# Transposes of the third and fifth pair's probabilities moved ahead of the values of two pairs on TensorE

## The diff under test

In the program of PE, `probs_q(2)` and `scores_q(5)` move from behind `values_q(0)` to ahead of it, and ahead of the wait for `fill_done`; `probs_q(4)` and `scores_q(7)` move from behind `values_q(2)` to ahead of it. Nothing else is changed on any engine.

```diff
--- before.py
+++ after.py
@@ -2713,15 +2713,15 @@
             scores_q(3)
             probs_q(1)
             scores_q(4)
+            probs_q(2)
+            scores_q(5)
             pe.wait_ge(fill_done, 8)
             values_q(0, nat)
-            probs_q(2)
-            scores_q(5)
             probs_q(3)
             scores_q(6)
-            values_q(2, nat)
             probs_q(4)
             scores_q(7)
+            values_q(2, nat)
             probs_q(5)
 
             def last_pairs(at):
```

## The computation

```python
def axial_gqa_attention(h, w_qkv, q_gain, k_gain, w_o):   # 16 heads of 64, 4 key/value heads
    qkv = h @ w_qkv
    ...
    q = apply_axial_rope(rmsnorm(q, q_gain), cos, sin) * (HEAD_DIM ** -0.5)
    k = apply_axial_rope(rmsnorm(k, k_gain), cos, sin)
    ...
    def attend_block(q_blk):                              # 128 queries
        scores = jnp.einsum('bkgqd,bksd->bkgqs', q_blk, kt).astype(jnp.float32)
        p = jax.nn.softmax(scores, axis=-1).astype(vt.dtype)
        return jnp.einsum('bkgqs,bksd->bkgqd', p, vt)
    ...
    return o @ w_o
```

## Where the time went without the edit

| | |
|---|---|
| median of 3 runs | 1288.31 us (1288.27 to 1288.72) |
| profiled execution, its time | 1287.72 us |
| profiled execution, its span | 1285.9 us |
| mean granted clock of TensorE | 0.999 |
| instructions | 17502 |
| read from HBM | 232.58 MB, 182 GB/s over the span |

### Its profile

The page is one execution under the profiler, slowest core; times in us unless marked ns, Lnnn a source line. Parts: engine busy times, 40 slices in busy tenths (PEclk is TensorE's granted clock), DMA queues, the critical chain, the costliest instruction groups (busy, mean ns, idle before and its releaser), DMA issues.

```text
span 1285.9 us, 17502 instructions
## 1 busy us (share of the span) xinstructions
PE 1274.2 (99%) x6921; PEld 1089.0 (85%) x6921; DVE 922.4 (72%) x1008; ACT 698.8 (54%) x849; POOL 129.8 (10%) x160
## 2 busy tenths in 40 slices
PE   9999999999999999999999999999999999999997
PEld 6878888888888888888886898888888888988886
DVE  5987765557677865566888785787778665777776
ACT  5664444445754444444658464566666563566564
POOL 3101100001241100000135110000001100000000
PEclk9999999999999999999999999999999999999999
DMA  9823655555643565555641543555557443455540
GB/s 352 307 99 129 211 197 196 188 185 198 223 144 106 211 228 185 185 190 192 253 173 66 199 161 145 199 188 183 188 193 262 173 162 113 162 194 196 192 168 33
DMA packets 36336, 235.57 MB, mean 183 GB/s; under 512 B 4248, under 2 KB 4624, under 8 KB 10288
## 3 DMA queue, kind: packets, MB, share of 16 engines
q1 hardware_dynamic: 30528, 217.07, 46.9%
q0 software_dynamic: 4736, 15.85, 3.7%
q10 hardware_dynamic: 1008, 1.77, 0.4%
HBM read 232.58 MB, written 2.10 MB: 182 GB/s over the span
## 4 chain that ended last, share of the span: by engine, by line
PE 94%; DVE 3%; ACT 1%; POOL 1%; issue 1%; DMA 0%; DVEq 0%; POOLq 0%; ACTq 0%
PE ps L2244 24%; PE ps L2238 12%; PE ps L2274 7%; PE ps L2275 7%; PE ps L2276 7%; PE ps L2073 4%; PE ps L2075 4%; PE ps L2074 4%; PE ps L2129 2%; PE ps L2130 2%; PE ps L2131 2%; PE ps L2041 2%; PE ps L2098 1%; PE ps L2099 1%; PE ps L2100 1%; PE ps L2158 1%
## 5 line engine op out<-in xcount | busy, mean ns | idle before, releaser
L1236 DVE TENSOR_TENSOR wl<-raw,wh 128x2048 fp32r<-128x2048 f32 x202 | 463.8, 2303 | 135.9 <-ACT wh L656 135.5
L656 ACT ACTIVATE wh<-raw 128x2048 fp32r<-128x2048 f32 x203 | 386.9, 1909 | 127.1 <-PE ps L2244 79.3
L2244 PE MATMUL ps<-xhl,wh 128*128 128x512 f32 x1360 | 324.4, 391 | 0.0
L2244 PEld LDWEIGHTS ps<-xhl,wh 128*128 128x128 f32 x1360 | 249.9, 188 | 48.4
L2238 PEld LDWEIGHTS ps<-xhl,wl 128*128 128x128 f32 x1360 | 173.4, 191 | 6.5 <-issue 0.8
L2238 PE MATMUL ps<-xhl,wl 128*128 128x256 f32 x1360 | 177.3, 283 | 0.0
L2274 PE MATMUL ps<-wh,hh 128*128 128x512 f32 x432 | 168.5, 390 | 0.2
L2276 PE MATMUL ps<-wh,hl 128*128 128x512 f32 x432 | 168.1, 389 | 0.0
L2275 PE MATMUL ps<-wl,hh 128*128 128x512 f32 x432 | 168.1, 389 | 0.0
L2274 PEld LDWEIGHTS ps<-wh,hh 128*128 128x128 f32 x432 | 81.1, 188 | 18.4 <-DVE hl L1569 1.1
L2276 PEld LDWEIGHTS ps<-wh,hl 128*128 128x128 f32 x432 | 81.1, 188 | 16.9
(11 more groups left out here) (326 smaller groups left out, 1805.4 us busy)
## 6 DMA issues: line engine op xcount, KB each, us to landing
raw<-in_w_slabs SPq DMA_DIRECT2D x203, 1024.0 KB, 4.8
raw<-in_w_slabs SPq DMA_DIRECT2D x4, 512.0 KB, 8.1
X<-in_x SPq DMA_DIRECT2D x2, 512.0 KB, 5.4
qk<-in_mem POOLq DMA_DIRECT2D x1, 1024.0 KB, 14.7
gains<-in_mem_norm POOLq DMA_DIRECT2D x2, 512.0 KB, 11.1
gains<-in_ln_mix_g POOLq DMA_DIRECT2D x2, 512.0 KB, 11.9
gains<-in_ln_mix_b POOLq DMA_DIRECT2D x2, 512.0 KB, 6.2
gains<-in_ln_ffn_g POOLq DMA_DIRECT2D x2, 512.0 KB, 4.1
```

Source lines behind the costliest of these rows:

```text
L656: nc.scalar.activation(wh[:, s % RING, :], raw[:, s % LOWS, :], ACT.Copy).then_inc(wh_ready, 1)
L1236: nc.vector.tensor_tensor(wl[:, s % LOWS, :], raw[:, s % LOWS, :], wh[:, s % RING, :].bitcast(F32), ALU.subtract)\
L2244: ins = nc.tensor.matmul(ps[bank + a], wa[:, kt, a * P:(a + 1) * P], xhl[:, kt, :, :], start=False, stop=(kt == KT - 1), skip_group_check= ...
```

## Expected

TensorE (PE), busy 1274.2 us, 99% of the span, was taken as the bound. A projection 5.06 us later took the profiled 1287.72 us to 1292.8; the runs' median, 0.59 higher, made it 1293.4 us, range 1291.4 to 1295.4.

## Measured

The kernel needs nearly the same time, 0.4% more.

The changed kernel takes 1293.34 us in the median of seven runs (1292.81 to 1294.53), the kernel before 1288.32 us in the runs beside it (1287.61 to 1289.21). The ratio is 1.004, with a 95% interval of 1.0029 to 1.0051: slower, by 5.02 us. The forecast was 1293.4 us.

The account below looks back on a forecast made before the run.

Parts of the forecast that it names:

- At most 0.80 us to win: From 686.0 to 700.4 us PE is busy 13.60 of 14.40 us, so closing every hole wins 0.80 us at most.
- The steps: Times from scores 4 to the output projection in the new order; the projection starts at 705.44 instead of 700.38, 5.06 us late.
- DVE is 0.06 quicker than ACT: Taken from copies behind transposes; with ACT's 1.99 us after values it set values to DVE copy at 1.93 us.
- Nothing takes it back: After 700.4 PE is busy 14.10 of 14.10 us, so its later work simply starts later and the 5.06 us stay.
- pair 7 is done in time: Its exponentials end near 708.7, reciprocal and division take 2.20, transposes come at 713.98; 3.1 us cover DVE's weight split.
- The hold on copy 2 not in force: Rival: DVE's copy 2 need not wait for values 0; projection 3.27 us late, 1291.6 us; chance 0.06.
- The holes close: Rival: PE's 13.60 us of work before the projection stand without a hole, not slower, 1287.5 us; chance 0.06.
- The clock falls: Rival: sparser PE work from 693.8 to 705.5 drops the clock to 1.2 from 2.4 GHz, 1297.3 us; chance 0.07.

Follow-up runs that it names:

- kernel with the third buffer: The whole change, but pair 2's transposed probabilities go to a third buffer, so copy 2 waits for no values and copy 4 for values 0 only: 1291.28 us.
- kernel with the first move: Against the kernel before, only transposes 2 and scores 5 pass in front of values 0; values 2 stay ahead of transposes 4: 1290.72 us, ratio 1.0019.
- the one with the output copy later: The whole change, but ACT's second output copy stands behind the exponentials of pair 6, its low part behind DVE's copies of pair 5: 1292.74 us.

## Looking back

### Why the prediction was right, point by point

**At most 0.80 us to win.** Nothing was won, so this bound was not put to the test. The gain that the order brings is there: transposes 2 come earlier, and with them the exponentials of pair 4, at 692.29, 3.60 us behind scores 4 where it was 4.17. ACT spends it on a longer wait: 2.69 us ahead of its half of copy 3.

**The steps.** Counted from the start of scores 4, as forecast and as measured: transposes 2 at 2.41 and 2.41; values 0 at 4.49 and 4.50; copy 2 at 6.42 and 6.55; transposes 4 at 11.15 and 11.28; values 2 at 13.23 and 13.37; ACT's second output copy at 15.22 and 15.36; the projection at 18.05 and 18.19. So the mechanism is the one foreseen, step for step. The sum came out 0.14 us low, and 0.12 of it is one term: from values to the DVE copy that they release. It was taken as 1.93 us, with 1.98 as the upper bound, and measures 2.05 and 2.06 (693.19 to 695.24, 702.06 to 704.12). "DVE is 0.06 quicker than ACT", which held behind transposes, does not hold behind values: ACT took 1.99 (702.06 to 704.05), as its row of before said. A second reading was off without harm: DVE's copy was given the 0.05 us that ACT and POOL take to release PE, and took 0.15 (695.24 plus 0.69, to 696.08). Transposes 3 and scores 6 came 0.23 and 0.20 us later than forecast, but transposes 4 waited for POOL in any case.

**Nothing takes it back.** Right: of 5.20 us in the stretch 5.02 are in the medians, and the runs of either kernel lie up to 1.7 us apart, which is more than the 0.18 between them. From the projection's first matmul to the end of the span it is 585.5 us in both. That the time came within 0.1 us of the forecast is luck: the stretch grew by 0.14 more than the sum, the median by 0.18 less than the stretch.

One step of this point was right by luck too: that pair 7 is done in time. The weight split on DVE ahead of its reciprocal was taken at the mean of 2.30 us, and 3.1 us were to cover it. In the changed kernel it takes 3.63:

```profile
708.51 3.63 DVE L1236 TENSOR_TENSOR wl<-raw,wh 128x2048 fp32r<-128x2048 f32 x1
```

```profile
710.05 0.21 ACT L1065 ACTIVATION_READ_ACCUMULATOR arena<-ps,nb,qsc 128x1 f32 x1
```

```profile
712.30 1.90 POOL L597 TENSOR_TENSOR arena<-arena,rr 128x1024 f32<-128x1024 f32 x1 [2.31 <-DVE rr L1868]
```

It did no harm because DVE began it before the exponentials of pair 7 were done (710.26); POOL's division ended 1.19 us ahead of transposes 7 at 715.39.

**The hold on copy 2 not in force.** Fell: DVE's 3.45 us wait names the values. The kernel with the third buffer is that rival made real: it was worked out to a stretch of 16.26 us (1291.6 us) and gives 16.22 (1291.28).

**The holes close.** Fell: it needed copy 2 no more than 0.1 us late, and it came 2.44 us late against scores 4 (6.55 against 4.11).

**The clock falls.** Fell. The windows of the changed kernel have PE busy for 4.94 of 7.00 and 5.88 of 8.50 us, with a granted clock of 1.00 (columns as in the earlier trace rows):

```profile
690.00:697.00 7.00, 4.94 (x32) 2.86 (x32) 3.19 (x6) 3.88 (x14) 2.94 (x2) 1.00 0.08 33
697.00:705.50 8.50, 5.88 (x40) 3.18 (x37) 4.43 (x10) 4.83 (x14) 3.78 (x2) 1.00 0.01 3
```

Transposes cost 1.03 us until the next group there (699.97 to 701.00), as before, so the array ran at the level of 2.4 GHz. The Trainium skill, in "TensorE: Matmul & The Clock Gate", section "A second HAM failure mode: psum-queue depth-cycling", tells of a kernel in which short idles between groups of matmuls came often enough to make the clock swing. Here five holes of 0.77 to 1.67 us within 17 us left the granted clock at 1.00.

### What to carry to other kernels

Before an instruction is moved back on a full engine, list who waits for its count on the other engines, and what stands behind those waits: with two buffers taken in turn, a late reader holds the next writer, and the hold travels on through everything that this engine would have done. Move a consumer back only as far as its buffers reach, or give the writer another buffer first; two holds in one chain can hide each other (here 1.97 and 0.73 us alone, 4.07 together), so lift them together before either is judged. A wait list names the last link (POOL here) and not the first (values on PE): follow it back through the engine that fed it.

### What the runs showed that was not expected

The start of the kernel differs between executions of the same lines. Six matmuls on zeros ahead of the first product with weights (line 2048) took 1.46 us in the kernel with the first move, 1.76 in that of before and 2.76 in the changed one, in PE's timelines:

```profile
5.75 1.46 PE L2048 MATMUL ps<-zero_bf 128*128 128x512 bf16 x6
```

```profile
6.73 1.76 PE L2048 MATMUL ps<-zero_bf 128*128 128x512 bf16 x6
```

```profile
6.88 2.76 PE L2048 MATMUL ps<-zero_bf 128*128 128x512 bf16 x6
```

No part of the change is near there. The kernel with transposes alone moved took 2.74 us too, and the one with the output copy later, which has the whole change, 1.46; so this 1.0 us belongs to the execution. The thirteenth matmul with weights came at 12.68 us before and at 13.84 in the changed kernel, 1.16 us late; that is most of the 1.30 us by which the profiled execution of the changed kernel was late at scores 4. The two executions with the slow start reach scores 4 at 688.69 and 688.32, the other seven between 687.39 and 687.68.

The record of the granted clock is 1.00 from 7 to 9 us both before and after. It is 1.00 over the first 5 us too, where seven matmuls of the same line and shape took 3.17 us in both, 0.45 each:

```profile
1.35 3.17 PE L2048 MATMUL ps<-zero_bf 128*128 128x512 bf16 x7 [1.35 <-POOL zero_bf L521]
```

The six took 0.46 each in the changed kernel and 0.24 in the one with the first move. The record of the clock alone does not tell these prices apart, and so the rival on the clock is judged above by the price of the transposes as well. Why the matmuls ran slower was not tried.
